# S5 taps and outputs issued inside projection blocks, with the next BT table waiting for the S5 chain

### What is the reference?

```python
h = layer_norm(x) * (1 + sc1) + sh1
u, q, k, v, z, b_raw, a_raw = jnp.split(h @ w_in, SPLITS, axis=-1)
y_a, h_re, h_im = s5_mixer(u, h_re, h_im, ...)    # complex diagonal scan, y = Re(C h) + D u, GELU, GLU
y_b, s_gdn, conv_buf = gdn_mixer(q, k, v, z, ...) # short conv + SiLU on q, k, v, then the delta rule
mix = concat([y_a, y_b], -1) @ w_out
# then layer norm, SwiGLU FFN, layer norm
```

### Which lines change?

In batches 0 to 2 the taps `s5_K` are issued inside the fourth block, after its first chunk, in place of after the third block. The outputs `s5_Y` of batches 0 to 2 are issued inside the first block of the next batch, after its first chunk, in place of after the fourth block. ScalarE evacuates the taps at the start of the fourth block's turn. VectorE makes the weights' remainder of that turn inside `s5_scan`, after the sum X, in place of after the chain. BT of batch b waits, beside the taps, for `s5_H` of batch b-1. The order of the last batch's taps and outputs stays.

```diff
-        def proj_block(e, slot, split_at, banks, bank_free, a_hi, a_lo, kt=KD, chunks=CH):
+        def proj_block(e, slot, split_at, banks, bank_free, a_hi, a_lo, kt=KD, chunks=CH, between=None):
...
                 last.then_inc(on["mm"], 1)
+                if between and c == 0:
+                    between()
...
             pool.wait_ge(on["a_mm"], alone(pool, count(b)))
+            pool.wait_ge(on["s5_H"], alone(pool, count(b)))
             combine(BT[:], tmp8, STEP, B1, B2, en1[:, gs, :], en2[:, gs, :], on["bt_ready"])
...
-        def s5_scan(dve, b):
+        def s5_scan(dve, b, slot, hi_at):
...
             dve.tensor_tensor(X[:], X[:], cG[:], ALU.add).then_inc(on["s5_x"], 1)
+            split_lo(dve, slot, hi_at)
             dve.wait_ge(on["s5_x"], count(b * 2 + 1))
...
+                first = isinstance(b, int) and b == 0
                 for n in range(4):
-                    in_block(pe, n % 2, b * 4 + (NU + n))
+                    between = None
+                    if n == 0 and not first:
+                        between = lambda: s5_Y(pe, b - 1)
+                    if n == 3 and not last:
+                        between = lambda: s5_K(pe, b)
+                    in_block(pe, n % 2, b * 4 + (NU + n), between)
                     if n == 0:
                         s5_A(pe, b)
                     if n == 1:
                         s5_Z(pe, b)
-                    if n == (1 if last else 2):
+                    if n == 1 and last:
                         s5_K(pe, b)
-                    if n == (2 if last else 3):
+                    if n == 2 and last:
                         s5_Y(pe, b)
...
-                    if at == 2 and final:
+                    if at == (2 if final else 3):
                         s5_evac_K(act, b)
...
-                        if at == 2 and not final:
-                            s5_evac_K(act, b)
...
-                    if at == (1 if final else 2):
-                        s5_scan(dve, b)
+                    scans = at == (1 if final else 2)
+                    if scans:
+                        s5_scan(dve, b, sl, n + 3)
...
-                        if not (final and at == 3):
+                        if not (final and at == 3 or scans):
                             split_lo(dve, sl, n + 3)
...
-                    else:
+                    elif not scans:
                         split_lo(dve, sl, n + 3)
```

More of the change, by code:

```diff
@@ L666, in s5_Y, with in_block @@
                 last.then_inc(on["y_out"], 1)
-        def in_block(e, slot, n):
+        def in_block(e, slot, n, between=None):
             def bank_free(c):
                 e.wait_ge(on["in_evac"], count(n * 3 + (c - 2)))
-            proj_block(e, slot, n + 1, (0, 1, 2), bank_free, hT_hi, hT_lo)
+            proj_block(e, slot, n + 1, (0, 1, 2), bank_free, hT_hi, hT_lo, between=between)
         def first_block(e, rows):
```

### Where does the old version spend its time?

The page is one execution under the profiler, slowest core; times in us unless marked ns, Lnnn a source line. Parts: engine busy times, 40 slices in busy tenths (PEclk is TensorE's granted clock), DMA queues, the critical chain, the costliest instruction groups (busy, mean ns, idle before and its releaser), DMA issues.

```text
span 1431.7 us, 29146 instructions
## 1 busy us (share of the span) xinstructions
PE 1376.2 (96%) x10652; PEld 1241.7 (87%) x10652; DVE 938.6 (66%) x1584; ACT 597.1 (42%) x1460; POOL 590.8 (41%) x654
## 2 busy tenths in 40 slices
PE   5999899989999999999999999999999999999996
PEld 3799899988988888888799999999999998886664
DVE  6527786774466666788797565555566557766767
ACT  6524344436465656534643333332232335443330
POOL 4888866871133323333233344344234423000362
PEclk9899999999999999999999999999999999999998
DMA  9431435334454453622234444445543469976741
GB/s 338 123 103 46 115 96 132 103 88 150 121 193 135 161 165 126 185 91 74 69 95 150 150 134 149 148 141 170 176 140 117 145 236 353 392 253 243 265 176 67
DMA packets 182233, 225.99 MB, mean 158 GB/s; under 512 B 17324, under 2 KB 120816, under 8 KB 182128
## 3 DMA queue, kind: packets, MB, share of 16 engines
q1 hardware_dynamic: 179248, 212.87, 46.3%
q10 hardware_dynamic: 2880, 11.72, 2.1%
HBM read 164.53 MB, written 58.85 MB: 156 GB/s over the span
## 4 chain that ended last, share of the span: by engine, by line
PE 62%; DVE 6%; ACT 4%; issue 3%; POOL 1%; DMA 1%; POOLq 0%; ACTq 0%; DVEq 0%; SPq 0%
PE bank L2343 29%; PE bank L2260 13%; PE bank L301 3%; PE bank L1674 2%; PE bank L1128 2%; PE bank L1137 2%; PE bank L1634 2%; PE bank L2274 2%; ACT hp L1724 1%; PE bank L1139 1%; PE bank L1170 1%; PE bank L1161 1%; ACT vp L1275 1%; PE bank L1088 1%; PE bank L1095 1%
## 5 line engine op out<-in xcount | busy, mean ns | idle before, releaser
L2260 PEld LDWEIGHTS bank<-split 128*128 128x128 f32 x924 | 173.4, 190 | 63.9 <-issue 17.5
L2260 PE MATMUL bank<-split 128*128 128x512 f32 x924 | 221.5, 397 | 7.4 <-DVE split L2382 7.4
L2343 PE MATMUL bank<-Tlo,rh 128*128 128x272 f32 x640 | 184.7, 289 | 0.0
L2343 PE MATMUL bank<-Thi,rh 128*128 128x272 f32 x640 | 184.2, 288 | 0.0
L2343 PE MATMUL bank<-Thi,rl 128*128 128x272 f32 x640 | 184.0, 288 | 0.0
L301 PE MATMUL bank<-hT_hi,whi 128*128 128x384 f32 (+1 forms) x504 | 167.0, 331 | 1.9 <-DVE wlo L291 1.7
L301 PE MATMUL bank<-hT_lo,whi 128*128 128x384 f32 (+1 forms) x504 | 165.1, 328 | 0.0
L301 PE MATMUL bank<-hT_hi,wlo 128*128 128x384 f32 (+1 forms) x504 | 165.1, 328 | 0.0
L2343 PE MATMUL bank<-hT_lo,rh 128*128 128x272 f32 x480 | 138.5, 289 | 0.0
L2343 PE MATMUL bank<-hT_hi,rl 128*128 128x272 f32 x480 | 138.4, 288 | 0.0
L2343 PE MATMUL bank<-hT_hi,rh 128*128 128x272 f32 x480 | 137.9, 287 | 0.0
(11 more groups left out here) (448 smaller groups left out, 3430.1 us busy)
## 6 DMA issues: line engine op xcount, KB each, us to landing
wada<-w_ada SPq DMA_DIRECT2D x12, 2048.0 KB, 9.1
raw<-w_up SPq DMA_DIRECT2D x40, 512.0 KB, 5.1
wsum<-w_down SPq DMA_DIRECT2D x11, 1024.0 KB, 6.8
wt<-wsum SPq DMA_DIRECT2D x11, 1024.0 KB, 4.0
rA<-sums SPq DMA_DIRECT2D x44, 256.0 KB, 6.0
rW<-wt SPq DMA_DIRECT2D x44, 256.0 KB, 6.0
wraw<-w_in SPq DMA_DIRECT2D x21, 512.0 KB, 4.1
rows<-convrow ACTq DMA_DIRECT2D x16, 577.5 KB, 3.5
```

The lines of the kernel that those rows point to most:

```text
L2260: last = pe.matmul(ps[down_bank(q, r)][:], a[:, rows], w, start=(k == 0 and m == 0), stop=(k == KH - 1 and m == 2))
L2343: last = pe.matmul(ps[banks[c]][:, 0:NC], w[:, ks], a, start=(n < 3 and k == 0 and p == 0), stop=(k == 3 and p == 2), skip_group_check=True)
```

### How long did it take before?

| what | value |
|---|---|
| median of three runs | 1433.44 us |
| the profiled execution: its own time, its span | 1433.45 us, 1431.7 us |
| TensorE matmul (PE) busy | 1376.2 us, 96% |
| VectorE (DVE) busy | 938.6 us, 66% |
| ScalarE (ACT) busy | 597.1 us, 42% |
| GpSimd (POOL) busy | 590.8 us, 41% |
| mean granted TensorE clock | 0.986 |
| PE busy from 145 to 195 us, granted clock | 44.50 of 50 us, 0.97 |
| PE busy from 195 to 245 us, granted clock | 49.50 of 50 us, 1.00 |
| PE busy from 295 to 350 us, granted clock | 50.66 of 55 us, 0.94 |

### What was expected?

The prediction took the POOL and VectorE chain ending in the last batch's CA, for which TensorE waits, as the bound. Its terms, -3 + 0 + 0 + 6, gave +3 us and 1436.4 us, range 1430.5 to 1440.5.

### Faster or slower?

About level: a run takes 0.33% more time than it did.

The changed kernel took 1438.51 us (median of eight runs, 1436.75 to 1440.23), the kernel before 1433.43 us (median of eight, 1432.73 to 1435.28). The recorded ratio is 1.0033, with a 95% interval of 1.0024 to 1.0043 (the two medians alone give 1.0035): the change made the kernel slower by about 5 us. The profiled execution of the changed kernel took 1437.16 us, its span is 1435.4 us.

A forecast was written before the change was run, and what follows sets the result against it.

The forecast's parts named there:

- at most 11 us could be had from TensorE's waits: TensorE in the four batches: 7.4 us waiting before outputs and 3.7 us for CA, so at most 11 us to gain.
- the 7.4 us before the outputs would go: TensorE's waits for the S5 chain's end vanish, as outputs come about 4 us later and the chain ends sooner.
- the chain on VectorE is some 5 us shorter without BT beside it: VectorE's S5 chain: about 5 us shorter without BT; rotation back 6.35 us beside BT, 2.62 us without.
- the last turn is 6 us longer, with BT in front of the phases: POOL's last turn: some 10 us of BT, starting 1.3 us later, less 5 us from the first phases: 6 us more.
- the first phases: POOL's first phases no longer meet VectorE's convolution (a copy 1.27 us there, 0.30 alone), estimated to save 5 us.
- batch 0's chain ends 3 us sooner: Batch 0's S5 chain was claimed to end about 3 us sooner, the -3 in the sum.
- the two middle turns give back all they lose: Middle turns: 6 us lost, regained by about 4 us shorter chain and some 3 us early phases, less 1 us: 0 each.
- CA beside the convolution: Middle turns: a cost of 1 us for CA running beside the convolution, taken off what those turns get back.
- The sum for the end of the last CA: The last batch's CA ends 3 us later (-3 + 0 + 0 + 6), and all that follows on TensorE moves as much.
- TensorE would then stand some 14 us at the last taps: TensorE before the last batch's taps: waits some 14 us for CA in place of 3.7.
- The way to the other side: BT at about 2 us an operation saves 4 us in three turns; CA 9 us sooner, 1427 us; over 0.2% faster: 0.23.

### Why the prediction came out right, point by point

The main cause: the table BT was put in front of the phases in a chain that alternates between POOL (the tables BT and CA and the phases) and VectorE (rotations and scan), and TensorE must wait for the end of that chain (the last batch's CA) before the last taps. The chain's end moved from 298.99 to 303.96 us, and the time from 1433.4 to 1438.5 us. Three runs show it. With BT's new wait taken out of the changed kernel it took 1434.29 us (ratio to the kernel before 1.0001). With that wait alone put into the kernel before it took 1438.26 us (1.0027). With seven eighths of BT left out of batches 1 to 3, in the changed kernel with the wait, it took 1424.50 us (0.9937).

In the points below a turn is the stretch from the end of one batch's chain to the end of the next; the last one goes to the end of the last CA.

- That at most 11 us could be had from TensorE's waits, and that the 7.4 us before the outputs would go: they went. But other small waits of 5.2 us came, and none of this moved the end, because TensorE still had to wait for the last CA. With the taps and outputs in their new places but without BT's wait, the kernel was neither faster nor slower, and the wait for CA was 7.3 us.
- That the chain on VectorE is some 5 us shorter without BT beside it: it was. The rotation back fell from 6.35 to 2.62 us and the product before it from 2.87 to 1.31 us, which is 5.3 us.
- That the last turn is 6 us longer, with BT in front of the phases: from the end of batch 2's chain to the end of the last CA it took 34.3 us before (264.72 to 298.99) and 40.5 us after (263.47 to 303.96), 6.2 us more. BT with its gaps takes 10.0 us there, the phases begin at the chain's end and no longer 1.1 us before it, and they fell from 27.9 to 23.0 us: 10.0 + 1.1 - 4.9 = 6.2. The prediction had put these 4.9 us at 5, for the first phases, which no longer meet the convolution. The first six operations on POOL did fall by 4.6 us together (7.5 to 2.9).
- That batch 0's chain ends 3 us sooner: 3.7 us (147.90 against 151.61).
- That the two middle turns give back all they lose: this was the term mis-sized. They took 56.8 and 56.3 us before and 57.7 and 57.9 us after, 0.9 and 1.5 us more. The prediction allowed 1 us for CA beside the convolution, and it took 2.4 us (4.13 against 6.55). That price stood in the trace of the kernel before: batch 0's convolution, which ran beside CA there, took 6.54 us.
- The sum for the end of the last CA, over batch 0, the two middle turns and the last one, was put at -3 + 0 + 0 + 6 = +3 us; measured, -3.7 + 0.9 + 1.5 + 6.2 = +4.9 us (298.99 to 303.96 us), and +5.1 us for the time by the medians. The range of 1430.5 to 1440.5 us held 1438.51 us, but it reached from 3 us faster to 7 us slower, so that alone says little. What the runs bear out is the place of the loss and the terms.
- That TensorE would then stand some 14 us at the last taps: it stood 11.4 us. CA came later than predicted, but TensorE came later too, as it lost the 5.2 us of new small waits on its way there: 3.7 + 7.4 + 5.0 - 5.2 = 10.9 us.
- The way to the other side, in which BT takes about 2 us an operation beside little work of VectorE, saves 4 us in each of three turns and brings 1427 us, did not come about: right behind the chain VectorE runs a convolution, and BT took 9.4 us there. In the turn of batch 1 it took 8.3 us. By these rows it could not have saved as much: BT's third operation took 3.22 to 3.28 us in all four batches of both kernels, and the whole of BT 7.3 us even in batch 0 (94.97 to 102.26 us in the kernel before), which leaves an estimated 2 us a turn. The working has a slip as well: 4 us in each of three turns are 12 us, and it counts 9 without a reason. What a shorter BT is worth, the run with seven eighths of it left out shows: BT took 4.4 us in place of 9.4 in batch 3, and the time was 14.0 us below the changed kernel.

The contention itself shows in the durations of operations that read two tiles of SBUF: the rotation back with BT beside it and without, 6.35 and 2.62 us, and the convolution with CA beside it and without, 6.55 and 4.13 us. Rotations that read one operand from a PSUM bank took 0.59 us beside CA, before and after, and the narrower one (128x276) 0.44 us beside CA in batch 3 and without it in batch 2.

The Trainium skill states in "SBUF — State Buffer", section "Who interferes with whom", that a VectorE instruction with two SBUF inputs contends with a GpSimd instruction that reads SBUF, and that one with at most one SBUF input, outside the two-port performance modes, does not. By that rule moving BT away from the scan moves the contention to the next VectorE instruction with two SBUF inputs. The trace agrees: behind the chain the convolution took 7.24 us beside BT. In the kernel before it stood beside the short first operations of the phases and took 4.22 us, and there it was POOL's operations that grew, a copy from 0.30 to 1.27 us.

What stays open: of two profiled executions of the changed kernel, 1437.16 and 1440.87 us, the second was 2.9 us longer behind the end of CA, in the gated DeltaNet between 392 and 598 us, and why is not known.

### What carries over to other kernels?

Where two engines hand a chain back and forth, work that seems to disturb one of them can be cheaper beside the chain than in it, if the busiest engine must wait for the chain's end: here 5.3 us saved on VectorE's turn put 10.0 us of BT into POOL's, of which the phases gave back 4.9. Before moving waits of the busiest engine, find the wait that ends last and what its releaser's chain consists of. Here 7.4 us of waits were removed ahead of that point, and nothing was gained, as the wait at it grew from 3.7 to 11.4 us. With seven eighths of BT left out of batches 1 to 3 the changed kernel took 9.7 us less than the kernel before; that much a shorter table on POOL can be worth in this order, and no way to make the whole table in that time was tried.

### What did the runs show of the hardware?

A longer wait of TensorE did not make the stretch at the lower clock longer in these two executions. In the kernel before the wait was 3.74 us, in the changed kernel 11.38 us. Stretches of the kernel before and, below them, of the changed kernel (us, busy time and instructions of PE, PEld, DVE, ACT and POOL, granted clock, DMA share, GB/s):

```profile
295.00:299.00 4.00, 0.31 (x3) 0.10 (x1) 3.83 (x8) 2.06 (x2) 3.84 (x2) 0.87 0.01 3
299.00:303.00 4.00, 3.95 (x25) 3.46 (x26) 3.83 (x5) 2.25 (x9) 3.37 (x7) 0.50 0.74 298
303.00:307.00 4.00, 4.00 (x19) 4.00 (x19) 3.92 (x4) 0.32 (x1) 3.80 (x4) 0.78 0.44 63
...
296.00:300.00 4.00, 0.00 (x0) 0.00 (x0) 3.34 (x6) 1.25 (x2) 3.35 (x5) 0.75 0.46 126
300.00:304.00 4.00, 0.00 (x0) 0.00 (x0) 3.82 (x5) 0.81 (x1) 3.81 (x2) 0.50 0.58 238
304.00:308.00 4.00, 3.99 (x25) 3.49 (x26) 3.97 (x5) 2.24 (x9) 3.40 (x7) 0.50 0.16 60
308.00:312.00 4.00, 4.00 (x24) 4.00 (x24) 3.92 (x4) 0.49 (x1) 3.80 (x4) 0.97 0.45 64
```

In the changed kernel the granted clock fell to 0.50 (1.2 of 2.4 GHz) while TensorE stood idle, and was back soon after 308 us: the matmuls were back at their short spacing (0.17 us in place of 0.32) at 308.3 us, 4.3 us after the work began again at 304.0. In the kernel before, work began again at 299.05 us and the short spacing came at 304.9 us, 5.9 us later. So 7.6 us more of waiting cost nothing more in clock here, and the clock at this wait does not explain the loss.

ScalarE's waits for the projection's weights rose from 16.7 to 65.0 us between 90 and 365 us. In the program the queue that loads them also carries the tables of the taps, which come later now; that this is the reason was not tried. From 140 us on no projection block waited for its remainder in the changed kernel, so these waits of ScalarE cost TensorE nothing there.
